# The order of the two paths of a branch inside an expert loop, on ScalarE, DVE and TensorE

## What was changed

The condition is turned round and the two bodies change places in the program, on the three engines that have the branch. What is computed, the waits, the tiles and the order of the work in either body are the same.

```diff
@@ scalar
             with act.Fori(0, EXPERTS) as e:
                 both_tiles = act.value_load(two_tiles[0:1, bass.ds(e, 1)], min_val=0, max_val=1)
-                with act.If(both_tiles > 0):
+                with act.If(both_tiles < 1):
+                    swiglu(N_MOE, e, 1, FB)
+                with act.Else():
                     swiglu(N_MOE, e, TT, FB)
-                with act.Else():
-                    swiglu(N_MOE, e, 1, FB)
@@ vector
             with dve.Fori(0, EXPERTS) as e:
                 both_tiles = dve.value_load(two_tiles[0:1, bass.ds(e, 1)], min_val=0, max_val=1)
-                with dve.If(both_tiles > 0):
+                with dve.If(both_tiles < 1):
+                    swiglu(N_MOE, e, 1, FB)
+                with dve.Else():
                     swiglu(N_MOE, e, TT, FB)
-                with dve.Else():
-                    swiglu(N_MOE, e, 1, FB)
@@ tensor
             with pe.Fori(0, EXPERTS) as e:
                 both_tiles = pe.value_load(two_tiles[0:1, bass.ds(e, 1)], min_val=0, max_val=1)
-                with pe.If(both_tiles > 0):
+                with pe.If(both_tiles < 1):
+                    swiglu(N_MOE, e, 1, FB, g_cols)
+                with pe.Else():
                     swiglu(N_MOE, e, TT, FB, g_cols)
-                with pe.Else():
-                    swiglu(N_MOE, e, 1, FB, g_cols)
```

## What the kernel has to compute

```python
D_MODEL = 1024; SEQ = 256; D_FF = 3584; N_EXPERTS = 8; TOP_K = 2

def swiglu(x, w_gate, w_up, w_down):
    return (jax.nn.silu(x @ w_gate) * (x @ w_up)) @ w_down

def moe_swiglu(x, router, w_gate, w_up, w_down):
    B, S, D = x.shape
    xt = x.reshape(B * S, D)
    logits = (xt @ router).astype(jnp.float32)
    top_v, top_i = lax.top_k(logits, TOP_K)
    gates = jax.nn.softmax(top_v, axis=-1)
    combine = jnp.sum(jax.nn.one_hot(top_i, N_EXPERTS, dtype=jnp.float32) * gates[..., None], axis=1)
    y = jnp.zeros((B * S, D), jnp.float32)
    for e in range(N_EXPERTS):
        y = y + combine[:, e:e + 1] * swiglu(xt, w_gate[e], w_up[e], w_down[e]).astype(jnp.float32)
    return y.astype(x.dtype).reshape(B, S, D)
```

## Where the time went without the edit

| what | before |
|---|---|
| time, median of 3 runs | 1814.76 us (1812.46 to 1817.0) |
| span of the profiled execution | 1811.0 us |
| TensorE matmul busy | 1659.4 us (92%) |
| DVE busy | 1263.9 us (70%) |
| ScalarE busy | 980.9 us (54%) |
| HBM read | 428.17 MB, 237 GB/s over the span |
| chain that ended last | PE 76%; DVE 13%; issue 7% |
| turns of the expert loop | 8, from about 569 to 1793 us: seven with one tile, one (704 to 954 us) with two |

### Its profile

How to read it: one execution, slowest core, us unless ns; L and a number is a source line. 1 busy time by engine, 2 the same in 40 slices (tenths; PEclk the granted TensorE clock), 3 DMA queues, 4 the chain that set the end, 5 groups by cost and what they waited for, 6 DMA issues and landing times.

```text
span 1811.0 us, 21757 instructions
## 1 busy us (share of the span) xinstructions
PE 1659.4 (92%) x7593; PEld 1347.3 (74%) x7594; DVE 1263.9 (70%) x1018; ACT 980.9 (54%) x836; POOL 98.1 (5%) x110
## 2 busy tenths in 40 slices
PE   6689999987877999999998998998998998998996
PEld 5567888877765787888876876886886786786785
DVE  4774444479966985644446886886886886985987
ACT  3633333342734775333335765765765775775773
POOL 0010000037302000000000000000000000000000
PEclk9989999988978999999998999999999999999999
DMA  9245555533033996555545996996996996996992
GB/s 287 77 142 200 186 186 186 186 125 108 1 116 105 360 371 233 186 186 186 186 163 192 368 347 233 371 363 219 371 360 219 350 367 227 361 364 231 346 365 77
DMA packets 180765, 430.36 MB, mean 238 GB/s; under 512 B 6873, under 2 KB 7057, under 8 KB 180672
## 3 DMA queue, kind: packets, MB, share of 16 engines
q1 hardware_dynamic: 179136, 424.34, 66.8%
q0 software_dynamic: 1536, 4.91, 0.9%
HBM read 428.17 MB, written 1.05 MB: 237 GB/s over the span
## 4 chain that ended last, share of the span: by engine, by line
PE 76%; DVE 13%; issue 7%; ACT 2%; DVEq 1%; DMA 1%; POOL 0%; SPq 0%; ACTq 0%
PE psum L1024 24%; PE psum L1025 24%; PE psum L1026 24%; DVE w_lo L644 5%; ACT w_hi L438 1%; PE psum L1224 1%; PE psum L1252 1%; DVE y_acc L845 1%; DVE cv L900 1%; DVE hT_lo L780 1%; DMA raw<-in_attn_w_qkv_dram 1%; DVE probs L690 1%; DVE row_max L695 1%; DVE stats L740 0%; DVE cv L876 0%
## 5 line engine op out<-in xcount | busy, mean ns | idle before, releaser
L644 DVE TENSOR_TENSOR w_lo<-raw,w_hi 128x2048 fp32r<-128x2048 f32 x402 | 921.1, 2300 | 349.2 <-ACT w_hi L438 333.3
L438 ACT ACTIVATE w_hi<-raw 128x2048 fp32r<-128x2048 f32 x402 | 767.8, 1914 | 347.3 <-PE psum L1026 341.2
L1024 PE MATMUL psum<-w_hi,xg_hi 128*128 128x512 f32 x1008 | 410.9, 408 | 42.7 <-DVE w_lo L644 23.0
L1025 PE MATMUL psum<-w_lo,xg_hi 128*128 128x512 f32 x1008 | 403.3, 400 | 0.0
L1026 PE MATMUL psum<-w_hi,xg_lo 128*128 128x512 f32 x1008 | 402.8, 400 | 0.0
L1024 PEld LDWEIGHTS psum<-w_hi,xg_hi 128*128 128x128 f32 x1008 | 192.7, 191 | 92.9 <-DVE w_lo L644 28.3
L1024 PE MATMUL psum<-w_hi,hT_hi 128*128 128x512 f32 x616 | 244.9, 398 | 13.1 <-DVE hT_lo L780 13.1
L1025 PE MATMUL psum<-w_lo,hT_hi 128*128 128x512 f32 x616 | 243.8, 396 | 0.0
L1026 PE MATMUL psum<-w_hi,hT_lo 128*128 128x512 f32 x616 | 243.7, 396 | 0.0
L1026 PEld LDWEIGHTS psum<-w_hi,xg_lo 128*128 128x128 f32 x1008 | 192.3, 191 | 47.2
L1025 PEld LDWEIGHTS psum<-w_lo,xg_hi 128*128 128x128 f32 x1008 | 192.9, 191 | 43.6
(11 more groups left out here) (187 smaller groups left out, 1339.4 us busy)
## 6 DMA issues: line engine op xcount, KB each, us to landing
raw<-in_moe_w_gate_dram SPq DMA_DIRECT2D x114, 1024.0 KB, 6.0
raw<-in_moe_w_up_dram SPq DMA_DIRECT2D x112, 1024.0 KB, 6.1
raw<-in_moe_w_down_dram SPq DMA_DIRECT2D x112, 1024.0 KB, 5.7
raw<-in_ffn_w_gate_dram SPq DMA_DIRECT2D x14, 1024.0 KB, 5.2
raw<-in_ffn_w_up_dram SPq DMA_DIRECT2D x14, 1024.0 KB, 5.1
raw<-in_ffn_w_down_dram SPq DMA_DIRECT2D x14, 1024.0 KB, 4.9
raw<-in_conv_pw_w_dram SPq DMA_DIRECT2D x12, 1024.0 KB, 5.0
raw<-in_attn_w_qkv_dram SPq DMA_DIRECT2D x6, 1024.0 KB, 15.9
```

What stands on the lines that cost most here:

```text
L438: nc.scalar.activation(w_hi[:, n0 % SPLIT, :], raw[:, n0 % RAW, :], ACT.Copy).then_inc(hi_ready, 1)
L644: nc.vector.tensor_tensor(w_lo[:, n0 % SPLIT, :], raw[:, n0 % RAW, :], w_hi[:, n0 % SPLIT, :].bitcast(fp32), ALU.subtract).then_inc(lo_rea ...
L1024: nc.tensor.matmul(o, st[0], mv[0], start=start, stop=False)
L1025: nc.tensor.matmul(o, st[0], mv[1], start=False, stop=False)
```

## Timing with the edit

Change in run time: +0.47%.

The changed kernel takes 1823.24 us (median of 4, 1821.63 to 1824.61) against 1814.4 us of before (1812.46 to 1817.0): ratio 1.0047, 95% interval 1.0033 to 1.0061. It is slower, by 8.8 us of the medians. The profiled executions have spans of 1820.5 and 1811.0 us.

The account below looks back on a forecast made before the run. TensorE was taken to bound the kernel, idling only at borders between turns, where DVE's code fetches delay it between one-tile turns. Terms -7.8 - 1.4 + 3.3 = -5.9 us gave 1809 us, range 1797 to 1829 us.

Parts of the forecast that it names:

- What bounds the kernel there: Borders between one-tile turns: TensorE, gapless inside turns, idles 5.67 us for DVE, delayed by 5.44 us and 1.56 us behind branches.
- the forecast saving of 5 x 1.56 us: Five borders joining one-tile turns: DVE's jump over the two-tile body goes from the head, 7.8 us less.
- the jump at the turn's end: End of one-tile turns: new jump over the two-tile body finds its target mostly fetched ahead; the 5.44 us stay.
- the jump that was removed: DVE at the head of one-tile turns: jump over the two-tile body, read as a far code fetch costing 1.56 us.
- The strongest opposite case: Turn's end: second far fetch costs 5.44 in place of 1.56 us; five borders +19 us, about 1836 us; slower outcome 0.28.
- The entry of the loop: Loop's entry: TensorE's own jump leaves 1.45 us without work, most of which goes, -1.4 us.
- The two-tile turn: Way into the two-tile turn: until now reached without a jump or gap, it gets one, about 3.3 us more.
- The way out of the two-tile turn: Border behind the two-tile turn, where TensorE fetches the head anew: changes little, no term in the sum.

## Afterwards

### Why the prediction was wrong

What happened, in one sentence: at a border between one-tile turns DVE now pays two full fetches of code, the jump from the end of the body over the two-tile body and then the branch back to the head (5.57 + 3.38 us), where before it paid one full fetch and the remainder of one that had been begun (5.44 + 1.56 us); TensorE waits for both, and the five turns behind the two-tile turn became 7.1 us longer in place of 7.8 us shorter.

- **What bounds the kernel there.** The prediction said that TensorE runs without gaps inside a turn and idles at the borders for DVE, which waits behind its branches and not for ScalarE. That was right at four of the five borders. At the first TensorE idled 6.42 us behind its own branch, and DVE's waits (5.31 and 1.81 us) cost nothing there, so the forecast saving of 5 x 1.56 us could have been 4 x 1.56 us at most. With a single body in the loop and no condition, DVE's back branch took 0.3 us in place of 5.4, and a turn 132.4 us in place of 139.4.
- **The step that failed: the jump at the turn's end.** The prediction took 5 x 1.56 = 7.8 us off, on the ground that the new jump over the two-tile body would find its target mostly fetched ahead. The trace after shows 5.4 to 5.6 us behind that jump. The five turns became 7.1 us longer in sum. With the order changed on DVE alone they lost 6.5 us, with it changed on TensorE and ScalarE alone 2.1 us, both in single profiled executions, the second the slowest of seven.
- **What the time of the halves does not show.** With DVE's order put back alone the kernel took 1823.22 us, about as long as with the whole change (1823.24; ratios to before 1.0037 and 1.0047): the five turns got back 5 us, but the turn behind the two-tile turn kept only 0.4 of its gain of 7.5 us. With the change on DVE alone it took 1827.3 us. So putting back DVE's order does not win the time back; what is shown for the five borders rests on the waits at each of them, and these follow DVE's order in both halves: about 5.5 and 3.4 us with the new one, 5.5 and 1.7 us with the old one.
- **Why the jump that was removed had been cheap.** The prediction took 1.56 us for the price of a far jump. It is the price of a far jump whose target lies soon behind code that has just been fetched: with 301 instructions more between the head and the one-tile body the same jump cost 2.8 to 3.0 us, and a turn 140.2 us. In the trace a packet of DVE's code moves just ahead of that jump (it starts at 1241.5 us, the jump at 1241.66) and none in the wait behind it; with the 301 instructions more, another one moves while DVE waits there. The jump at the turn's end has no such help, and the branch back to the head that now follows it costs 3.3 to 3.5 us.
- **The strongest opposite case was half right.** It had the jump at the turn's end cost 5.44 us, which it does, but left the 5.44 us of the back branch beside it, for +19 us. The 5.4 us are the price of a fetch while weights load. With the loads of the expert loop cut to an eighth, the jump at the end cost 2.8 to 3.1 us and the back branch of the old order 2.7 to 3.0 us. While DVE stands still no buffer comes free, the DMA engines run dry (share 0.69 in the first wait, 0.02 in the second), and so only the first far jump at a border pays the higher price: 5.57 + 3.38 us against 5.44 + 1.56 us.
- **How much reaches the end.** TensorE's wait for DVE grew by about 1.8 us at four borders (5.67 to 7.49 us at one of them), and at the first 7.60 us took the place of TensorE's own 6.42 us: 8.3 us in sum, while the turns grew by 7.1 us. Behind a gap TensorE runs at the lower of its two clocks (granted clock 0.50 over the 3.43 us behind the gap of 7.60 us). Fewer matmuls ran so behind the five gaps of after: 43 against 56 have 0.55 us or more. They start 0.43 us apart and the others 0.23 us, which gives back about 2.6 us by this estimate. Why there were fewer is not shown. The Trainium skill, page "TensorE: Matmul & The Clock Gate", section "Part 1: The HAM clock gate", ties that engine's clock to its recent activity; the matmuls of 0.63 us behind each of these gaps, against 0.39 us elsewhere, agree.
- **The entry of the loop.** -1.4 us was forecast for TensorE's jump that goes; -0.9 us was measured. TensorE's gap of 2.19 us went, but 1.20 us of waiting for the first w_lo came in its place.
- **The two-tile turn.** +3.3 us was forecast from the longest jump of TensorE's sequencer seen so far, at a moment without traffic. It became 9.5 us: the jump takes 6.4 us of the sequencer while weights load (DMA share 0.72), TensorE idles 7.09 us where it idled 0.36, and runs 14 of its next matmuls at the lower clock. With the loads cut to an eighth it idles 4.26 us there. That term was too small by a factor of almost three.
- **The way out of the two-tile turn.** "Changes little" was wrong as well, on the other side: the turn behind it became 7.5 us shorter, TensorE's gap of 8.32 us going down to 1.74 us and, a little later, 1.05 us for w_lo. It needs both engines: with only TensorE and ScalarE changed TensorE's gap went too, but it then waited 6.29 us for DVE's three jumps; with only DVE changed TensorE still idled 8.19 us for its own. So entry and exit of the two-tile turn come to +2.0 us together.
- **The end.** 1.6 us more behind the last ye_lo were in no term. They are TensorE's last 16 matmuls at a granted clock of 0.69 in place of 1.00. The 16 took 5.5 us also with DVE's order changed alone, with the longer body, and with small loads in either order, and 3.9 to 4.0 us in the kernel before, with TensorE and ScalarE changed alone, and with one body. Why the clock was lower there was not tried and stays open.

The whole: +7.1 (the five turns, with DVE's two fetches at each border: the main cause) + 9.5 - 7.5 (the two-tile turn's borders) - 0.9 (entry) + 1.6 (clock at the end) - 0.3 (ahead of the loop) = +9.5 us by the two traces, +8.8 us by the medians. The five turns alone missed their forecast by 14.9 us, and all terms together by 15.4 us. The other terms missed too, by +6.2, -7.5, +0.5, +1.6 and -0.3 us, and nearly cancel.

### What to carry to other kernels

In a hardware loop with two bodies, moving the common one behind the head does not take its far jump away, it moves it to the turn's end; look for which far jump already profits from code that is being read ahead, and which one falls into a stretch with heavy loads. Read the wait behind each branch in the chain of waits (the engine's sequencer rows and the "issue" between them) before taking one of them as a saving. If two engines fetch at the same border, the change to one engine alone says little of the change to both: here one half was slower than the whole and the other about as slow.

### What the runs showed of the hardware

- On DVE a taken branch costs 0.3 us if its target is still held, 2.7 to 3.1 us if it has to be fetched with hardly any traffic (share 0.15 to 0.19 where it was read), and 5.3 to 5.6 us with the DMA engines at about 0.7. Directly behind another far jump a fetch without traffic takes 3.3 to 3.6 us (3.8 once).
- On DVE a far jump whose target lies near behind freshly fetched code costs 1.56 to 1.8 us; 301 instructions more in between made it 2.8 to 3.0 us.
- TensorE holds more of its code than DVE. Its branch back over a one-tile body (more than a thousand instructions) took 0.2 us of the sequencer in most turns of the kernel before, 6.5 us behind the two-tile turn and 6.05 us one turn later. The Trainium skill, page "Runtime: NRT & Kernel Launch", section "Instruction fetch mechanics", gives TensorE four times the instruction memory of the other engines; these rows agree in so far as it holds more than DVE; by how much no run shows.

Branches of TensorE's sequencer, by source line, in the kernel after (min/median/max ns; the first row is the loop's back branch, the second the condition and the jump at a body's end):

```profile
L1377 PEldq COMPARE_BRANCH  x8: 67/209/3637, 705.5 to 1798.1; - x8
L1379 PEldq COMPARE_BRANCH  x15: 77/169/6416, 566.7 to 1797.8; - x15
```

The medians are hits, the maxima are the two borders of the two-tile turn: 6.4 us into it, 3.6 us out of it.
